# A gather of expert rows by eight tokens and sixteen picks, and TensorE sums in column tiles of 32

## What was changed

A v gather no longer takes pick k of all 128 tokens. It takes all 16 picks of eight tokens. The numbers of the experts and the weights must therefore be turned from one token per partition to one (token, pick) pair per partition. For each unit VectorE spreads them over 128 columns with a mask, TensorE multiplies that with a 0/1 matrix of 16 groups, and VectorE copies the numbers, or spreads the weights into 32 columns per row. TensorE adds row after row in one of four column tiles of 32 columns, which are the 32 tokens that the row's eight belong to. ScalarE's diagonals and VectorE's share of the last 20 rows are gone; the lag of the v rows is 22 in place of 20, and two masks and constants move in memory.

```diff
-U_RING, V_RING, DIAGS = 4, 4, 7
-V_LAG, DIAG_LAG = 20, 18
-SHARED_ROWS = ((ALL_ROWS - 20, ALL_ROWS),)
+U_RING, V_RING = 4, 4
+V_LAG, SPREAD_AT = 22, 3
+GROUPS, IN_GROUP, STRIPS, STRIP_T = 16, 8, 4, 32
...
 def weave(first, end, mixer):
-        if step[0] != "row" or step[1] % TOPK == TOPK - 1:
+        if step[0] != "row" or step[1] % TOPK in (SPREAD_AT - 1, TOPK - 1):
             continue
...
 # GpSimd, expert_row
+                    if v % TOPK == 0:
+                        pool.wait_ge(*banks.freed(("score", v // TOPK + 2)))
                     if no:
-                        pool.wait_ge(*v_done(v_turns[i][no - 1]))
+                        pool.wait_ge(*summed.done(v_turns[i][no - 1]))
...
-                    gather(peer_v, v_buffer(v), v_fills(v), v)
+                    gather(peer_v, idx_v, v_buffer(v), v_fills(v), v)
...
 # ScalarE
-                a_.activation(diags[:, at * P:(at + 1) * P], ident[:, :], ACT.Copy,
-                              scale=wgt[:, col:col + 1]).then_inc(diag_ready, 1)
...
 # VectorE, topk, gelu_args, weights
+                    ins = v_.tensor_scalar(idx_v[:, of_unit(unit - 2)], bank(key)[:, IDX_AT:IDX_AT + TOPK], 0.0, None,
+                                           ALU.add)
...
+                v_.scalar_tensor_tensor(out=by_place(picked_of(unit)), in0=each_place(tk["flat"]),
+                                        scalar=float(layer * NEXP), in1=own_place, op0=ALU.add,
+                                        op1=ALU.mult).then_inc(picked_ready, 1)
...
+                v_.tensor_tensor(by_place(pair_weights[:, :]), each_place(part[:, mine]), own_place,
+                                 ALU.mult).then_inc(gelu_step, 1)
...
-                v_.scalar_tensor_tensor(out=wgt[:, mine], in0=gel[:, mine], scalar=1.0, in1=part[:, mine],
-                                        op0=ALU.add, op1=ALU.mult).then_inc(weights_ready, 1)
+                v_.scalar_tensor_tensor(out=by_place(pair_weights[:, :]), in0=each_place(gel[:, mine]), scalar=1.0,
+                                        in1=by_place(pair_weights[:, :]), op0=ALU.add,
+                                        op1=ALU.mult).then_inc(weights_ready, 1)
+            def spread_weights(unit):
+                dve.wait_ge(*banks.filled(key))
+                if unit >= 2:
+                    dve.wait_ge(*summed.done((unit - 1) * TOPK - 1))
...
+                v_.tensor_tensor(dst, of_pair[:, :].unsqueeze(1).unsqueeze(1).broadcast_to([P, 4, STRIPS, IN_GROUP]),
+                                 bank(key)[:, 0:TOPK].rearrange("p (q j) -> p q j", q=4).unsqueeze(3).broadcast_to(
+                                     [P, 4, STRIPS, IN_GROUP]), ALU.mult).then_inc(banks.frees(key), 1)
...
+                if k == SPREAD_AT and 1 <= unit <= UNITS:
+                    spread_weights(unit - 1)
-                if past >= 0 and added_by_dve(past):
-                    add_row(past)
...
 # TensorE
+                if unit >= 2:
+                    t_.matmul(dst[:, IDX_AT:IDX_AT + TOPK], picked_of(unit - 2), of_group[:, :], start=True, stop=True)
...
+            def pair_columns(unit):
+                pe.wait_ge(weights_ready, unit + 1)
+                t_.matmul(dst[:, 0:TOPK], pair_weights[:, :], of_group[:, :], start=True,
...
-                    pe.wait_ge(diag_ready, summed.at(row))
+                    if turn_no == 0:
+                        pe.wait_ge(*banks.freed(("wv", of)))
                     pe.wait_ge(*v_landed(row))
-                        ins = t_.matmul(acc[:, hf * 512:(hf + 1) * 512], diags[:, at * P:(at + 1) * P],
-                                        v_buffer(row)[:, hf * 512:(hf + 1) * 512],
-                                        start=first == 0, stop=row == last_of_pe[n])
+                        ins = t_.matmul(acc[tokens_at, hf * 512:(hf + 1) * 512], spread[:, at:at + STRIP_T],
+                                        v_buffer(row)[:, hf * 512:(hf + 1) * 512], start=first < STRIPS,
+                                        stop=first >= BLOCK_ROWS - STRIPS, tile_position=(0, STRIP_T * strip))
+                if k == SPREAD_AT - 1 and 1 <= unit <= UNITS:
+                    pair_columns(unit - 1)
```

More of the change, by code:

```diff
@@ L31 @@
 BIAS = 272
+GB_SIZE = 2176
 V_BMOD, V_N1, V_N2, V_CQ, V_CTX, V_C, V_END = 0, 48, 56, 64, 66, 74, 82
@@ L56 @@
 ALL_ROWS = UNITS * TOPK
-U_RING, V_RING, DIAGS = 4, 4, 7
-V_LAG, DIAG_LAG = 20, 18
-SHARED_ROWS = ((ALL_ROWS - 20, ALL_ROWS),)
[L63 to L68, removed]
+U_RING, V_RING = 4, 4
+V_LAG, SPREAD_AT = 22, 3
+GROUPS, IN_GROUP, STRIPS, STRIP_T = 16, 8, 4, 32
+IDX_AT = 2 * NKEYS
 def near(n):
@@ L461, in fills_of @@
         return [(("g", 1, l, b, j), 1, step) for j in range(2)]
-    if kind == "row" and step[1] % TOPK == TOPK - 1 and step[1] // TOPK + 3 < UNITS:
+    if kind == "row" and step[1] % TOPK == SPREAD_AT - 1 and 1 <= step[1] // TOPK <= UNITS:
+        return [(("wv", step[1] // TOPK - 1), 1, ("row", step[1] + 1))]
+    if kind == "row" and step[1] % TOPK == TOPK - 1 and step[1] // TOPK + 3 < UNITS + 2:
         return [(("score", step[1] // TOPK + 3), 1, ("row", step[1] + 1))]
@@ L504, in build @@
         SC = sb("scratch", 3776)
-        GB = sb("bias_or_small_weights", 2304)
+        GB = sb("bias_or_small_weights", GB_SIZE)
         TK = sb("topk", 771)
-        diags = sb("weight_diagonals", DIAGS * P)
+        spread = sb("weight_columns", 2 * TOPK * STRIP_T)
+        picked = sb("masked_experts", 2 * P)
+        pair_weights = sb("masked_weights", P)
+        idx_v = sb("pair_experts", 4 * TOPK, u32)
+        of_group, in_group, of_pair = sb("group_of_token", GROUPS), sb("place_in_group", IN_GROUP), sb("place_of_pair", IN_GROUP)
         block_sum = sb("block_sum", D)
@@ L541, in build @@
         part = sb("gated_dots", 2 * TOPK)
[L542 removed]
+        mpp = ML[:, 8064:8064 + 4 * P]
         x_mid = nc.dram_tensor("x_between_layers", (4 * P, D), f32).ap()
@@ L643, in of_unit, with by_place, each_place, picked_of @@
             return slice(unit % 4 * TOPK, (unit % 4 + 1) * TOPK)
+        def by_place(ap):
+            return ap.rearrange("p (i k) -> p i k", i=IN_GROUP)
+        def each_place(ap):
+            return ap.unsqueeze(1).broadcast_to([P, IN_GROUP, TOPK])
+        own_place = in_group[:, :].unsqueeze(2).broadcast_to([P, IN_GROUP, TOPK])
+        def picked_of(unit):
+            return picked[:, unit % 2 * P:(unit % 2 + 1) * P]
         plan = whole_order()
@@ L786, in build @@
         u_done, tokens_ready = sem("u_rows_done"), sem("tokens_ready")
-        pe_rows = [r for r in range(ALL_ROWS) if not added_by_dve(r)]
-        summed = Steps(sem("v_rows_summed"), pe_rows)
-        added = Steps(sem("v_rows_added"), [r for r in range(ALL_ROWS) if added_by_dve(r)])
+        summed = Steps(sem("v_rows_summed"), range(ALL_ROWS))
         idx_ready, gelu_ready, weights_ready = sem("experts_ready"), sem("gelu_ready"), sem("expert_weights_ready")
         gelu_step, args_ready = sem("gelu_step"), sem("gelu_args_ready")
-        gates_ready, diag_ready, sum_copied = sem("gates_staged"), sem("diagonals_ready"), sem("peer_sum_copied")
+        gates_ready, picked_ready, sum_copied = sem("gates_staged"), sem("masked_experts_ready"), sem("peer_sum_copied")
+        places_ready = sem("places_ready")
         top_ready, gexp_ready = sem("top_ready"), sem("gate_exp_ready")
@@ L846, in v_landed @@
             return v_fills(row), 16 * (earlier + no + 1)
[L848 to L858, removed]
         block = ctx.enter_context(nc.Block())
@@ L1015, in _ @@
             g.tensor_copy(iota[:, :], iota_i[:, :]).then_inc(setup, 1)
+            g.memset(spread[:, :], 0.0).then_inc(setup, 1)
             g.tensor_tensor(pick[:, :], ident[:, 0:2], ident[:, 32:34], ALU.add).then_inc(picker, 1)
@@ L1074, in rope_keys_of, with gather @@
                 rope(("ukv", l, b))
-            def gather(table, buffer, row_in, row):
+            def gather(table, numbers, buffer, row_in, row):
                 col = row // TOPK % 4 * TOPK + row % TOPK
                 g.indirect_dma_start(buffer, None, table,
-                                     bass.IndirectOffsetOnAxis(ap=idx_st[:, col:col + 1], axis=0),
+                                     bass.IndirectOffsetOnAxis(ap=numbers[:, col:col + 1], axis=0),
                                      ).then_inc(row_in, 16)
@@ L1087, in row_u @@
                     pool.wait_ge(u_done, row - U_RING + 1)
-                gather(peer_u, u_ring[row % U_RING], u_in[row % U_RING], row)
+                gather(peer_u, idx_st, u_ring[row % U_RING], u_in[row % U_RING], row)
             def expert_row(r):
@@ L1420, in vectors @@
                     dve.wait_ge(setup, SET_UP)
+                    v_.tensor_reduce(of_group[:, :].rearrange("p (q j) -> p q j", q=4),
+                                     ident[:, :].rearrange("p (j q i) -> p q j i", j=4, q=4), AX.X,
+                                     ALU.add).then_inc(places_ready, 1)
```

(89 more changed lines are left out.)

12 lines of the change are left out of this document (4 added, 8 removed).

## The computation

```python
def peer(h, wq, sub_keys, u, v):                # one block of 128 tokens at a time
    q = (xb @ wq).reshape(n, PEER_HEADS, 2, half)
    s = jnp.einsum('nhpk,pmk->nhpm', q, sub_keys)
    sv, si = lax.top_k(s, PEER_TOPK)
    ...
    top_s, top_j = lax.top_k(cand_s, PEER_TOPK)
    e = jnp.take_along_axis(cand_i, top_j, axis=-1)          # 8 heads x 16 experts of 16384, per token
    g = jax.nn.softmax(top_s, axis=-1)
    act = jax.nn.gelu(jnp.einsum('nd,nhkd->nhk', xb, u[e]))
    return jnp.einsum('nhk,nhkd->nd', (g * act), v[e])       # rows of 1024 float32
```

## The kernel as it stood

| what | value |
|---|---|
| time, median of 3 | 4307.49 us (4300.9 to 4318.6) |
| profiled execution, span | 4295.3 us |
| TensorE (PE) busy | 3531.0 us, 82% |
| VectorE (DVE) busy | 2580.9 us, 60% |
| ScalarE (ACT) busy | 759.0 us, 18% |
| GpSimd (POOL) busy | 2588.3 us, 60% |
| bytes moved | 1521.29 MB, mean 354 GB/s |
| of it the two gathers | 1342.34 MB, 82.9% of the 16 DMA engines' span |
| granted TensorE clock, mean | 0.967 |

### One profiled run, no edit

One profiled execution on the slowest core, in us unless ns is written; L12 is line 12 of the kernel. 1 busy time (PEld: TensorE's weight loads), 2 busy tenths in 40 slices (PEclk: granted clock), 3 DMA queues, 4 the chain that ended last, 5 costly groups with the idle time before them and its releaser, 6 DMA issues.

```text
span 4295.3 us, 37781 instructions
## 1 busy us (share of the span) xinstructions
PE 3531.0 (82%) x10578; PEld 1680.6 (39%) x10578; DVE 2580.9 (60%) x6691; ACT 759.0 (18%) x2324; POOL 2588.3 (60%) x2835
## 2 busy tenths in 40 slices
PE   7798999889887778887877999998888877777776
PEld 3444555444343233433422555543433422222222
DVE  2545567757665665656565555776766566666654
ACT  2112212212111121211111122221211111111110
POOL 1256456666665666766666654666666666666665
PEclk8999999999999999999999999999999999999999
DMA  7887999999999999999999899999999999999998
GB/s 278 317 288 265 339 362 358 365 387 379 348 365 382 380 355 348 349 351 370 383 379 373 296 331 338 368 358 375 385 346 370 362 368 374 367 370 372 370 370 327
DMA packets 461412, 1521.29 MB, mean 354 GB/s; under 512 B 47092, under 2 KB 67352, under 8 KB 460696
## 3 DMA queue, kind: packets, MB, share of 16 engines
q0 software_dynamic: 368640, 1342.34, 82.9%
q1 hardware_dynamic: 92156, 176.43, 11.3%
q10 hardware_dynamic: 412, 0.11, 0.0%
HBM read 1513.04 MB, written 5.67 MB: 354 GB/s over the span
## 4 chain that ended last, share of the span: by engine, by line
PE 37%; DMA 19%; issue 18%; POOL 18%; DVE 5%; another core or an unknown queue 3%; ACT 1%; SPq 0%; ACTq 0%; DVEq 0%; POOLq 0%
PE expert_sum L2200 20%; POOL expert_rows L1079 16%; DMA expert_rows<-in_peer_v,experts 14%; PE work L1959 4%; DMA expert_rows<-in_peer_u,experts 4%; PE work L2151 3%; PE work L2166 2%; DVE expert_rows L1863 2%; PE work L1905 2%; PE work L2095 2%; PE work L2122 1%; POOL stat_rstd L1029 1%; PE work L1934 1%; PE work L2051 1%
## 5 line engine op out<-in xcount | busy, mean ns | idle before, releaser
L2200 PE MATMUL expert_sum<-expert_rows,weight_diagonals 128*128 128x512 f32 x5080 | 2505.5, 623 | 588.9 <-DMA expert_rows<-in_peer_v,experts 446.8
L1863 DVE CUSTOM_DVE_ANT_0 expert_rows<-expert_rows,tokens 128x1024 f32<-128x1024 f32 x1280 | 1557.0, 1217 | 912.3 <-DMA expert_rows<-in_peer_u,experts 806.2
L1079 POOL DMA_INDIRECT expert_rows<-in_peer_v,experts x1280 | 1233.9, 964 | 1006.2 <-PE expert_sum L2200 566.9
L2200 PEld LDWEIGHTS expert_sum<-expert_rows,weight_diagonals 128*128 128x128 f32 x5080 | 912.8, 195 | 1848.4 <-issue 1676.7
L1079 POOL DMA_INDIRECT expert_rows<-in_peer_u,experts x1280 | 1219.9, 953 | 449.2 <-issue 358.4
L1376 ACT ACTIVATE weight_diagonals<-ident,expert_weights 128x128 f32<-128x128 f32 x1270 | 446.4, 392 | 568.7 <-PE expert_sum L2200 217.3
L1959 PE MATMUL work<-weight_ring,h_or_mixed 128*128 128x384 f32 (+3 forms) x768 | 237.3, 463 | 12.4 <-DMA weight_ring<-in_w_in 10.6
L1905 PE MATMUL work<-ident,scratch 128*128 128x128 f32 (+1 forms) x770 | 127.2, 289 | 97.9 <-DVE scratch L1479 32.1
L1959 PEld LDWEIGHTS work<-weight_ring,h_or_mixed 128*128 128x128 f32 x768 | 140.1, 193 | 115.3 <-issue 61.1
L1905 PEld LDWEIGHTS work<-ident,scratch 128*128 128x128 f32 (+1 forms) x770 | 97.7, 145 | 186.8 <-issue 86.1
L1315 ACT ACTIVATE scratch<-work,neg_max 128x640 f32<-128x640 f32 (+3 forms) x108 | 73.0, 676 | 502.2 <-DVE neg_max L1640 290.9
(11 more groups left out here) (192 smaller groups left out, 2409.1 us busy)
## 6 DMA issues: line engine op xcount, KB each, us to landing
weight_ring<-in_w_mod SPq DMA_DIRECT2D x20, 2048.0 KB
weight_ring<-in_peer_wq SPq DMA_DIRECT2D x16, 2048.0 KB
weight_ring<-in_w_out SPq DMA_DIRECT2D x15, 2048.0 KB
expert_rows<-in_peer_u,experts POOLq DMA_INDIRECT x1280
expert_rows<-in_peer_v,experts POOLq DMA_INDIRECT x1280
weight_ring<-in_w_in SPq DMA_DIRECT2D x11, 1536.0 KB
expert_rows<-in_w_mod SPq DMA_DIRECT2D x4, 2048.0 KB, 13.7
weight_ring<-in_t_pool SPq DMA_DIRECT2D x4, 2048.0 KB
```

The source lines that it names most:

```text
L1079: g.indirect_dma_start(buffer, None, table, bass.IndirectOffsetOnAxis(ap=idx_st[:, col:col + 1], axis=0),).then_inc(row_in, 16)
L1863: v_.tensor_tensor_reduce(out=u_ring[r % U_RING], in0=u_ring[r % U_RING], in1=tokens[:, :], scale=1.0, scalar=0.0, op0=ALU.mult, op1=ALU.a ...
L2200: ins = t_.matmul(acc[:, hf * 512:(hf + 1) * 512], diags[:, at * P:(at + 1) * P], v_buffer(row)[:, hf * 512:(hf + 1) * 512], start=first = ...
```

## Forecast, written ahead of the run

The kernel was taken as bound by its gathers, with bytes unchanged; minus 35 and minus 30 us, plus 15 and 5 us, made minus 45 us: 4262 us, 8 times in 10 between 4180 and 4345.

## On the chip

New time over old: 1.0039, so close to no change.

The changed kernel takes 4328.66 us (median of 20) where the kernel before takes 4311.69 us (median of 20): a ratio of 1.0039, 95% interval 1.0028 to 1.0049, so it is slower by about 17 us. One of its 20 executions, 4476.71 us at a granted clock of 0.819, is left out of the ratio.

What follows compares the result with a forecast made beforehand.

Steps and rivals of the forecast that it cites:

- The diagonals' waits outside the heavy stretches: TensorE's waits for ScalarE's diagonals, away from the stretches full of mixer work; their removal was to give minus 30 us.
- The 1150 us of stretches full of mixer work: Where PE is over 90% busy: gathers were to come half way to the light rate, 3%, minus 35 us.
- The overlap of two rows: Where rows piled up behind the mixer, one's end may overlap the next in another tile: at most a quarter row's time.
- A lone row's latency: In light stretches a row's float32 products stay in one column tile one after another; latency expected unchanged.
- the strongest way to the other side: VectorE and TensorE waits for each other, or tile-shape changes, stop both 1 us per unit net: about 4385 us.
- The handoff: Five VectorE operations and two small products per unit: VectorE's 80 us over 80 units, perhaps 15 us reaching the chain.
- The last rows, TensorE's alone: At the program's end, the last 22 rows are added by PE alone: perhaps 5 us more.

## Afterwards

### Why the prediction was wrong

The forecast was a gain of 45 us; the kernel became 17 us slower. The main cause: the additions outweigh the one gain. Handing numbers and weights over from tokens to pairs costs 12 to 22 us, and the longer lag with its end 10 us, while the column tiles give only 10 to 19 us net, and the diagonals' removal, from which much was expected, gives nothing that shows: a kernel without diagonals, handoff and tiles took 1.0032 of the time before, and the two small changes that it still held, each put into the kernel before by itself, make 1.0030. The ledger, each part from a kernel that had it alone or lacked it:

| part | worth |
|---|---|
| v rows 22 behind, and the end added by TensorE alone | +10 us (ratio 1.0024) |
| no mixer step behind the third row | +3 us (1.0006, its interval holds 1) |
| no diagonals | about 0 (1.0032 without them, 1.0030 as the sum of the two above) |
| column tile, net | -10 to -19 us (1.0061 to 1.0039 with the handoff, 1.0032 to 0.9987 without) |
| of that: change of tile shape | +27 us (4387.42 us with all rows in one tile, 4360.38 us with the whole array) |
| of that: overlap of rows | -37 us (1.0124 with all rows in one tile to 1.0039) |
| handoff of numbers and weights | +12 to +22 us (1.0032 to 1.0061 with the whole array, 0.9987 to 1.0039 with the tiles) |

By their intervals, the parts that are differences of two ratios are uncertain by 8 to 11 us each. If the tiles are put in first and the handoff after them, the parts are 10 + 3 + 0 - 19 + 22 = 16 us, where 17 were measured. That agreement proves little, as the last step ends at the changed kernel itself; what was measured independently is that the first two parts make up the 1.0032.

Point by point:

- The diagonals' waits outside the heavy stretches were to give 30 us: this step failed. The 180.7 us that were read as TensorE standing still are for the most part, 150.2 us, waits of its weight load; its products idled 30.5 us for the diagonals. A kernel without them, with constant weights in their place, took 1.0032 of the time before. TensorE's idle time ahead of the rows was 588.9 us with the diagonals and 580.1 us in that kernel, where the landing of the v row, which the products needed as well, ends 497.7 us of it in place of 446.8.
- The 1150 us of stretches full of mixer work were to come half way to the rate of the light ones, for 35 us: this failed too. From 350 to 900 us the rate stayed at 346 GB/s, and from 2300 to 2900 us it went from 342 to 336. TensorE, over 90% busy there, was taken for the limit on the gathers and was to be relieved. It was not: its busy time went from 495.67 to 499.89 us in the first stretch and from 543.50 to 530.11 us in the second. Over the whole program the rows saved 174 us of it, and longer mixer steps and the handoff's products took 149 us back. With the tiles but without the handoff it was 14 us lighter in the first stretch, for 348 GB/s. Whether TensorE limits the gathers there is not shown.
- The overlap of two rows was put at no more than a quarter of a row's time: wrong in size. Two rows that have landed take 1.92 us in two tiles, and took 3.60 us in one undivided array. A lone row's latency barely moved, from 1.95 to 1.90 us, as forecast. The Trainium skill, page TensorEngine Tiling (Array Packing), section Key Properties, says that different tiles can execute in parallel; this trace agrees, by the 1.92 us.
- The change of tile shape between rows and mixer stood only in the strongest way to the other side, and had no term in the sum. It costs about 0.3 us for a row between two mixer steps (1.72 to 1.84 us from the row to the step, 1.06 to 1.25 us from the step to the next row) and 27 us in all, in a kernel whose rows all go to one column tile, so that the change of shape is left without the overlap. The Trainium skill, page TensorEngine Tiling (Array Packing), section Key Properties, says that changing the tiling mode, and not just the tile, drains the TensorE; the trace agrees: the mixer's weight load behind a row started 0.43 us ahead of its product in the kernel before and starts 0.01 us ahead of it in the kernel after.
- The handoff was to cost 15 us: right in size, 12 to 22 us measured. The five VectorE operations are 1.37 us a unit for an estimate of 1 us.
- The last rows, TensorE's alone, were to cost 5 us. In the kernel before with the v rows 22 behind and that end, it is 47.3 us from VectorE's last u product to the end of the program, for 42.4 us: 5 us, as estimated. But that kernel is 10 us slower in all; the other 5 us were not found.
- The sum, 45 us less at 4262 us, thus kept its two costs, 15 and 5 us, near enough, and had two gains, 35 and 30 us, in whose place the runs show 10 to 19 us, from the tiles. That the time still lies between 4180 and 4345 us is due to the width of that range and not to the sum.

Two things stay open. Through which wait the handoff's 12 to 22 us come to the path was not tested: the masks, the products and the waits of VectorE and TensorE for each other were only taken out together. The trace of the kernel after shows candidates, TensorE busy 56 us with the two small products and idle 19.5 us for the masked weights. And the granted clock fell from 0.967 to 0.951, which is time at the lower of its two levels (1.2 against 2.4 GHz) of (1 - 0.951) / 0.5 of 4334.9 us, 425 us, for 283 us before. What that costs was not isolated, and it may be part of why the mixer's products take longer. In the profiled executions it went with the overlap: 0.951 and 0.952 in the two kernels whose rows overlap, 0.959 to 0.968 in the six without overlap, the kernel before among them.

### What to carry to other kernels

A wait that the profile puts on one engine is worth removing only as far as the next releaser lies behind it, and a wait of TensorE's weight load is not yet idle time of its products; a kernel that simply leaves the suspected work out, with constants in its place, prices that before anything is built. Where rows of a reduction are summed in column tiles between products of the whole array, count the changes of shape as well as the overlaps: here the changes took 27 us of the 37 us that the overlap gave. And rows that one engine adds alone at the end of the program, where one of two gathered streams runs by itself, lie on the path: with a longer lag and no help from VectorE the end grew by 5 us here.

### What the runs showed of the hardware

- Products in different column tiles of 32 ran side by side although they stand one behind the other in TensorE's program: two rows of four float32 records each in 1.92 us, where one alone took 1.90 us. With all rows in the same tile the end of the program ran at 1.74 us a row, in four tiles at 1.38 us.
- Where the tile shape changed, the next weight load did not run ahead: the mixer's began 0.01 us before its product behind a row in a column tile of 32, and 0.43 us before it behind a row of the whole array.
- In the two kernels whose rows overlap TensorE was at the lower clock level for longer (granted clock 0.951 and 0.952), and a row that falls there takes 3.45 us in place of 1.90. The kernel after, PE's timeline, and the granted clock of that stretch (0.54, behind the busy times):

```profile
4211.23 3.45 PE L2213 MATMUL expert_sum<-expert_rows,weight_columns 128*32 128x512 f32 x4 [2.00 <-DMA expert_rows<-in_peer_v,pair_experts]
...
4211.23:4214.68 3.45, 3.45 (x4) 0.53 (x4) 1.05 (x1) 0.00 (x0) 2.54 (x3) 0.54 1.01 405
```

- A gather of 16 picks of eight tokens moves as fast as one of a single pick of 128 tokens: 3579 and 3575 us of packet time (82.1% of 4359.4 and of 4354.3 us) for the same 368640 packets.
